# Feed-forward products of a four-part encoder trunk as seven block products in place of eight

### What is the reference?

```python
D_MODEL, SEQ, DEPTH, D_FF = 1024, 512, 2, 2816
def swiglu_ffn(h, w_gate_up, w_down):
    gu = jnp.einsum('btd,df->btf', h, w_gate_up)
    g, u = gu[..., :D_FF], gu[..., D_FF:]
    return jnp.einsum('btf,fd->btd', jax.nn.silu(g) * u, w_down)
# in trunk, for each layer i
    h = rms_norm(x, norm_ffn[i])
    x = x + swiglu_ffn(h, ffn_w_gate_up[i], ffn_w_down[i])
```

### Which lines change?

For each column block i of 128 hidden features, up and gate (over the first and the last 512 input features) are the 2x2 blocks A11 A12 / A21 A22, and the normed batches (first and last 512 features, batch 0 and 1) the blocks B11 B12 / B21 B22. The four results (up and gate for both batches) come from seven products with A11, A12, A22 and four sums S1 to S4, and B11, B21, B22 and four sums T1 to T4. P1 = A11 B11, P2 = A12 B21, P3 = S4 B22, P4 = A22 T4, P5 = S1 T1, P6 = S2 T2, P7 = S3 T3. Products that share a result accumulate in one PSUM bank, and where two results need one partial sum it is copied out in between (`snap_p1`, `snap_p5`, `snap_u2` on ScalarE; `add_c11`, `add_c12`, `add_c22` on VectorE).

POOL makes the sums of weight blocks in the raw slots (`block_sums_13`, `block_sums_24`) and half of T3 and T4. All of T1 to T4 and their high and low parts are made once, at the start of the stage.

The hidden activations are no longer kept: for each pair of column blocks seven tiles of 256 KB (four blocks and three sums; a fourth sum takes the place of one block) are stored to a tensor in DRAM, 77 stores for each layer. After the last column the down products run on their own, again seven for eight, as 42 blocks: seven passes over the hidden features, six loads of two pairs (the sixth of one). Each block loads its activations back, splits them and the weights, and a pass ends with four additions to x. POOL makes the sums of down blocks. The down weights are loaded into the room of the normed batches.

The order of the chunks in the norm ahead of attention follows the order in which the passes finish. All feed-forward code is straight; the loops are gone.

```diff
+ring = at("ring", [P, 7, 2, T], F32R, o_ring)
...
+w2 = at("w2", [P, 3, 2, 2, T], F32R, o_ring)
+a2 = at("a2", [P, 3, 2, 2, T], F32R, o_ring + 24 * K)
+raw2 = at("raw2", [P, RAW, 2, T], F32, o_raw)
+act_d = nc.dram_tensor("act_d", [2, 7, P, NPAIR, T], F32).ap()
...
+def load_gu(layer, i, gate):
...
+    elif n >= RAW:
+        prev = n - RAW - 2 * NF * layer
+        c = prev // 2
+        sp.wait_ge(f_sum, 4 * (NF * layer + c + 1))
+        if prev % 2:
+            sp.wait_ge(f_lo, split_no(layer, c, G_A22))
+        else:
+            sp.wait_ge(f_lo, max(split_no(layer, c, G_S3), split_no(layer, c, G_A12)))
...
+def store_even(layer, i):
+    j = i // 2
+    tiles = act_tiles(layer, i)
+    sp.wait_ge(act1, NF * layer + i + 1)
+    store(layer, j, "B11", tiles[1])
+    sp.wait_ge(t_1, NPAIR * layer + j + 1)
+    store(layer, j, "T1", tiles[2])
+def store_odd(layer, i):
+    j = i // 2
+    sp.wait_ge(act1, NF * layer + i + 1)
+    store(layer, j, "B21", act_y[1])
+    sp.wait_ge(act0, NF * layer + i + 1)
+    store(layer, j, "B22", act_y[0])
+    sp.wait_ge(t_3, NPAIR * layer + j + 1)
+    store(layer, j, "T3", act_tiles(layer, i - 1)[0])
+    sp.wait_ge(t_2, NPAIR * layer + j + 1)
+    store(layer, j, "T2", act_y[2])
+    sp.wait_ge(t_4, NPAIR * layer + j + 1)
+    store(layer, j, "T4", act_y[3])
...
+def load_act(layer, k):
+    name = D_ACT[k // NBLK]
+    sp.wait_ge(stored[name], 16 * (NPAIR * layer + blk(k).stop))
...
+    else:
+        sp.wait_ge(a2_lo, N_BLOCK * layer + k - 2)
+    kk = N_BLOCK * layer + k
+    sp.dma_start(raw2[:, act_slot(layer, k), 0:blk_len(k), :],
+                 act_d[layer, k // NBLK, :, blk(k), :]).then_inc(ab_in[kk % RAW], 16)
...
+    for i in range(3, NF):
+        if i + 1 < NF:
+            load_gu(layer, i + 1, 0)
+        if (i - 1) % 2 == 0:
+            store_even(layer, i - 1)
+        else:
+            store_odd(layer, i - 1)
+        if i + 1 < NF:
+            load_gu(layer, i + 1, 1)
...
+    later = [("A12", jj) for jj in range(NBLK)]
+    for jj in range(NBLK):
+        later += [("A21", jj), ("A22", jj)]
+    for k in range(3, N_BLOCK):
+        load_act(layer, k)
+        for name, jj in later[2 * (k - 3):2 * (k - 2)]:
+            load_wd(layer, name, jj)
...
+def gate_up(layer, i, k):
+    n = NF * layer + i
+    p, moving, where = {1: (G_A11, "B11", 0), 2: (G_A12, "B21", 1), 3: (G_S4, "B22", 2), 4: (G_A22, "T4", 0),
+                        5: (G_S1, "T1", 2), 6: (G_S2, "T2", 0), 7: (G_S3, "T3", 0)}[k]
+    out = g_bank[i % 2][where]
...
+    elif k == 6:
+        pe.wait_ge(s_p1, n + 1)
+    elif k == 3:
+        pe.wait_ge(s_p5, n + 1)
+    elif k == 7:
+        pe.wait_ge(s_u2, n + 1)
+    elif k == 4:
+        pe.wait_ge(c22, n + 1)
+    pe.wait_ge(f_lo, split_no(layer, i, p))
+    for j in range(4):
+        if i == 0:
+            pe.wait_ge(h_lo, 28 * layer + 4 * ("B11", "B21", "T1", "T2", "B22", "T3", "T4").index(moving) + j + 1)
+        whi, wlo = ring[:, p, 0, j * P:(j + 1) * P], ring[:, p, 1, j * P:(j + 1) * P]
+        for t, (w, m) in enumerate(three(whi, wlo, h[:, j, 0, :], h[:, j, 1, :])):
+            ins = pe.matmul(out[:, :], w, m, start=k in (1, 2, 5) and j == 0 and t == 0,
+                            stop=k in (2, 3, 4) and j == 3 and t == 2, skip_group_check=True)
+    ins.then_inc(d_p[k], 1)
...
+def down_block(layer, k):
+    q, jj = k // NBLK, k % NBLK
+    banks = d_bank[0 if q in (0, 2, 4, 6) else 1]
+    pe.wait_ge(w2_lo, N_BLOCK * layer + k + 1)
+    pe.wait_ge(a2_lo, N_BLOCK * layer + k + 1)
...
+            whi, wlo = w2[:, k % 3, f, 0, m * P:(m + 1) * P], w2[:, k % 3, f, 1, m * P:(m + 1) * P]
+            s = (k + 1) % 3
+            for t, (w, h) in enumerate(three(whi, wlo, a2[:, s, f, 0, :], a2[:, s, f, 1, :])):
+                ins = pe.matmul(banks[m][:, :], w, h, start=q in (0, 1, 3) and first and t == 0,
+                                stop=q in (1, 5, 6) and jj == NBLK - 1 and t == 2, skip_group_check=True)
+            if jj == NBLK - 1:
+                ins.then_inc(rows_done, 1)
+    if jj < NBLK - 1:
...
+    gate_up(layer, 0, 1)
+    mean_square(k, 1, bank[7])
+    gate_up(layer, 0, 2)
+    gate_up(layer, 1, 1)
+    gate_up(layer, 0, 5)
+    gate_up(layer, 1, 2)
+    gate_up(layer, 1, 5)
+    gate_up(layer, 0, 6)
+    gate_up(layer, 0, 3)
+    gate_up(layer, 1, 6)
+    gate_up(layer, 0, 7)
+    gate_up(layer, 1, 3)
+    gate_up(layer, 0, 4)
+    gate_up(layer, 1, 7)
+    gate_up(layer, 2, 1)
+    gate_up(layer, 1, 4)
+    for i in range(2, NF):
+        if i > 2:
+            gate_up(layer, i, 1)
+        gate_up(layer, i, 5)
+        gate_up(layer, i, 6)
+        gate_up(layer, i, 3)
+        gate_up(layer, i, 7)
+        gate_up(layer, i, 2)
+        gate_up(layer, i, 4)
+    for b in range(N_BLOCK):
...
+    for i in range(2, NF):
+        if i > 2:
+            silu_0(layer, i - 1)
+            w_split(layer, i, G_A22)
+            snap_p1(layer, i)
+            if i + 1 < NF:
+                w_split(layer, i + 1, G_A11)
+        snap_p5(layer, i)
+        if i + 1 < NF:
+            w_split(layer, i + 1, G_S1)
+        snap_u2(layer, i)
+        if i + 1 < NF:
+            w_split(layer, i + 1, G_S2, 2)
+        silu_1(layer, i)
+        if i + 1 < NF:
+            w_split(layer, i + 1, G_S3, 2)
...
+    nc.scalar.copy(w2[:, k % 3, 0:n, 0, :], src).then_inc(w2_hi, 1)
+    act.wait_ge(ab_in[kk % RAW], 16 * (kk // RAW + 1))
+    nc.scalar.copy(a2[:, (k + 1) % 3, 0:n, 0, :], raw2[:, act_slot(layer, k), 0:n, :]).then_inc(a2_hi, 1)
...
+def snap_u2(layer, i):
+    n, j = NF * layer + i, NPAIR * layer + i // 2
+    act.wait_ge(d_p[6], n + 1)
+    nc.scalar.copy(act_tiles(layer, i)[1][:, :], g_bank[i % 2][0][:, :]).then_inc(s_u2, 1)
...
+def pair_sums(layer, i):
+    n, t = NF * layer + i, act_tiles(layer, i)
+    dve.wait_ge(act0, n + 1)
+    dve.wait_ge(act1, n + 1)
+    if i % 2 == 0:
+        nc.vector.tensor_tensor(t[2][:, :], t[0][:, :], t[1][:, :], ALU.subtract).then_inc(t_1, 1)
+        return
+    e, j = act_tiles(layer, i - 1), NPAIR * layer + i // 2
+    nc.vector.tensor_tensor(e[0][:, :], t[0][:, :], e[0][:, :], ALU.subtract).then_inc(t_3, 1)
+    dve.wait_ge(t_1, j + 1)
+    nc.vector.tensor_tensor(t[2][:, :], t[0][:, :], e[2][:, :], ALU.subtract).then_inc(t_2, 1)
+    dve.wait_ge(t_2, j + 1)
+    nc.vector.tensor_tensor(t[3][:, :], t[1][:, :], t[2][:, :], ALU.subtract).then_inc(t_4, 1)
...
+def block_lo(layer, k):
+    q, jj, n = k // NBLK, k % NBLK, blk_len(k)
+    dve.wait_ge(w2_hi, N_BLOCK * layer + k + 1)
+    src = s2_of(jj) if q == 2 else wd[("A11", "A12", "", "A21", "A11", "A12", "A22")[q]][:, blk(k), :]
+    nc.vector.tensor_tensor(w2[:, k % 3, 0:n, 1, :], src, w2[:, k % 3, 0:n, 0, :].bitcast(F32),
+                            ALU.subtract).then_inc(w2_lo, 1)
+    dve.wait_ge(a2_hi, N_BLOCK * layer + k + 1)
+    s = (k + 1) % 3
+    nc.vector.tensor_tensor(a2[:, s, 0:n, 1, :], raw2[:, act_slot(layer, k), 0:n, :],
+                            a2[:, s, 0:n, 0, :].bitcast(F32), ALU.subtract).then_inc(a2_lo, 1)
...
+    for i in range(2, NF):
+        if i > 2:
+            hidden_0(layer, i - 1)
+            w_split(layer, i, G_A22)
+            pair_sums(layer, i - 1)
+            if i + 1 < NF:
+                w_split(layer, i + 1, G_A11)
+        if i + 1 < NF:
+            w_split(layer, i + 1, G_S1)
+        add_c12(layer, i)
+        if i + 1 < NF:
+            w_split(layer, i + 1, G_S2, 2)
+        add_c22(layer, i)
+        hidden_1(layer, i)
+        add_c11(layer, i)
+        if i + 1 < NF:
+            w_split(layer, i + 1, G_S3, 2)
...
+def block_sums_13(layer, i):
+    up, gate = up_raw(layer, i), gate_raw(layer, i)
+    unit_landed(pool, layer, i, 0)
+    unit_landed(pool, layer, i, 1)
+    pool.wait_ge(f_lo, split_no(layer, i, G_A11))
+    nc.gpsimd.tensor_tensor(out=up[:, 0:T], in0=up[:, 0:T], in1=gate[:, 0:T], op=ALU.subtract
+                            ).then_inc(f_sum, 1)
+    nc.gpsimd.tensor_tensor(out=gate[:, 0:T], in0=gate[:, 0:T], in1=gate[:, T:2 * T], op=ALU.add
+                            ).then_inc(f_sum, 1)
+def block_sums_24(layer, i):
+    up, gate = up_raw(layer, i), gate_raw(layer, i)
+    s = 4 * (NF * layer + i)
+    if i >= 1:
+        pool.wait_ge(f_lo, split_no(layer, i - 1, G_S4))
+    elif layer == 1:
+        pool.wait_ge(wo_filled, 16)
+    pool.wait_ge(f_sum, s + 1)
+    nc.gpsimd.tensor_tensor(out=s_tmp[:, 0, :], in0=gate[:, T:2 * T], in1=up[:, 0:T], op=ALU.subtract
+                            ).then_inc(f_sum, 1)
+    pool.wait_ge(f_sum, s + 3)
+    nc.gpsimd.tensor_tensor(out=s_tmp[:, 1, :], in0=up[:, T:2 * T], in1=s_tmp[:, 0, :], op=ALU.subtract
+                            ).then_inc(f_sum, 1)
...
+def swiglu(layer):
+    block_sums_13(layer, 1)
+    block_sums_24(layer, 1)
+    for j in range(4):
+        t4_full(layer, j)
+    for j in range(4):
+        t3_full(layer, j)
+    for i in range(2, NF):
+        block_sums_13(layer, i)
```

(66 more changed lines are left out.)

1195 lines of the change are left out of this document (763 added, 432 removed).

### What does the profiler show before the change?

How to read it: one execution, slowest core, us unless ns; L and a number is a source line. 1 busy time by engine, 2 the same in 40 slices (tenths; PEclk the granted TensorE clock), 3 DMA queues, 4 the chain that set the end, 5 groups by cost and what they waited for, 6 DMA issues and landing times.

```text
span 1947.0 us, 21720 instructions
## 1 busy us (share of the span) xinstructions
PE 1884.5 (97%) x8533; PEld 1548.3 (80%) x8533; DVE 913.0 (47%) x1276; ACT 530.3 (27%) x821; POOL 148.4 (8%) x123
## 2 busy tenths in 40 slices
PE   6999999999999999889898999999999999999998
PEld 5778888888888888578776787888888888888887
DVE  5834323433342244765878877532343234233424
ACT  6521111111111111443577564311111111111110
POOL 2100000000000000432224212000000000000000
PEclk9999999999999999899999999999999999999999
DMA  4112111110212011034112113211111011102102
GB/s 170 55 44 65 44 36 51 56 52 23 63 45 63 22 65 44 11 92 125 44 49 60 44 54 94 70 44 43 45 62 46 27 59 49 59 22 65 44 12 87
DMA packets 145201, 107.14 MB, mean 55 GB/s; under 512 B 4418, under 2 KB 134516, under 8 KB 145140
## 3 DMA queue, kind: packets, MB, share of 16 engines
q1 hardware_dynamic: 145140, 106.31, 18.1%
HBM read 96.86 MB, written 4.19 MB: 52 GB/s over the span
## 4 chain that ended last, share of the span: by engine, by line
PE 45%; DVE 2%; ACT 2%; issue 2%; DVEq 0%; ACTq 0%
PE bank L402 44%; DVE raw_max L1393 1%; ACT pt_hi L1052 1%; PE bank L686 1%; DVE pt_lo L1447 0%; ACT w_hi_t L771 0%; PE bank L575 0%; DVE nmax L1399 0%; DVE w_lo_t L1114 0%; ACT L967 0%; ACT tmp L957 0%; ACT prob L1019 0%; DVE tmp L1120 0%; ACT tmp L956 0%; DVE o_lo L1472 0%
## 5 line engine op out<-in xcount | busy, mean ns | idle before, releaser
L402 PE MATMUL bank<-half_hi,w_hi_t 128*128 128x512 f32 x1600 | 634.8, 397 | 17.7 <-DVE half_lo L1135 11.2
L402 PE MATMUL bank<-half_lo,w_hi_t 128*128 128x512 f32 x1600 | 627.0, 392 | 0.0
L402 PE MATMUL bank<-half_hi,w_lo_t 128*128 128x512 f32 x1600 | 626.9, 392 | 0.0
L402 PEld LDWEIGHTS bank<-half_hi,w_hi_t 128*128 128x128 f32 x1600 | 302.5, 189 | 89.9 <-DVE half_lo L1135 17.0
L1266 DVE TENSOR_TENSOR tmp<-tmp,bank 128x512 f32<-128x512 f32 x88 | 60.5, 688 | 648.1 <-PE bank L402 419.5
L402 PEld LDWEIGHTS bank<-half_hi,w_lo_t 128*128 128x128 f32 x1600 | 302.7, 189 | 63.7
L402 PEld LDWEIGHTS bank<-half_lo,w_hi_t 128*128 128x128 f32 x1600 | 302.9, 189 | 62.4 <-issue 1.4
L1279 DVE TENSOR_TENSOR x<-bank,x 128x512 f32<-128x512 f32 x352 | 237.0, 689 | 168.9 <-PE bank L402 168.9
L402 PE MATMUL bank<-act_hi,w_hi_t 128*128 128x512 f32 x704 | 277.0, 393 | 0.0
L402 PE MATMUL bank<-act_lo,w_hi_t 128*128 128x512 f32 x704 | 274.5, 390 | 0.0
L402 PE MATMUL bank<-act_hi,w_lo_t 128*128 128x512 f32 x704 | 274.3, 390 | 0.0
(11 more groups left out here) (111 smaller groups left out, 1356.0 us busy)
## 6 DMA issues: line engine op xcount, KB each, us to landing
raw<-in_ffn_w_gate_up SPq DMA_DIRECT2D x88, 512.0 KB, 4.1
raw<-in_ffn_w_down SPq DMA_DIRECT2D x44, 512.0 KB, 3.6
raw<-in_attn_w_qkv SPq DMA_DIRECT2D x24, 512.0 KB, 4.0
raw<-in_attn_w_o SPq DMA_DIRECT2D x16, 512.0 KB, 4.1
tmp<-tmp SPq DMA_DIRECT2D x80, 64.0 KB, 2.0
xin<-in_x_prompt SPq DMA_DIRECT2D x4, 512.0 KB, 4.9
xin<-in_x_sample SPq DMA_DIRECT2D x4, 512.0 KB, 10.3
out_y_prompt<-yout SPq DMA_DIRECT2D x4, 512.0 KB, 3.3
```

The costliest lines, as they stand in the source:

```text
L402: ins = pe.matmul(out, w, m, start=first and i == 0, stop=last and i == n - 1)
```

### How fast was the old version?

| | us |
|---|---|
| median of 3 runs (1950.07 to 1951.08) | 1951.06 |
| span of the profiled execution, from its first to its last instruction | 1947.0 |
| TensorE busy in it | 1884.5 |
| VectorE / ScalarE / POOL busy | 913.0 / 530.3 / 148.4 |
| moved by DMA | 107.14 MB |

### What did the forecast say?

TensorE's matmul count was taken to bound the feed-forward stages. From the 1947.0 us span: -180.3 + 36 + 44 + 20 + 1 - 11.4 - 2 = 1854.3, with 4.1 around it 1858; range 1800 to 1910.

### What happened to the run time?

Faster: a run takes 3.2% less time than it did.

The changed kernel takes 1888.03 us (median of 4 runs, 1886.25 to 1891.91) against 1951.07 of the kernel before on the same chip: a ratio of 0.9676 [0.9662, 0.9689], 63 us faster where 93 were forecast. Its profiled execution spans 1885.9 us, 61.1 under 1947.0. First the page's busy shares (columns as in the earlier trace rows), then three of its groups and one of its transfers.

The account below looks back on a forecast made before the run.

Parts of the forecast that it names:

- late rival: Down blocks: loads and POOL/VectorE turns meet, late low parts free load slots late; 1928 at worst, 1893 halfway; chance 0.17.
- Matmuls (1): Feed-forward stages: 792 fewer matmuls at 0.2276 us each, 2772 left in a layer; -180.3 us.
- Columns (2): Steady columns: gate load behind stores on SP delays the u2 copy, so P7 starts late; +36 us, bounds 0 and 70.
- Start (3): Start of each feed-forward stage: products wait for VectorE's norm, T operands and turns with POOL; +44 us, bounds 23 and 55.
- Down (4): Down blocks: VectorE's low parts take turns with POOL's 1024-wide weight sums; +20 us, bounds 0 and 40.
- far side: Down blocks: a turn's cost grows with width, a pair 3.3 us, two pairs 6.6 a block; 10 us a layer, chosen.
- near side: Down blocks: a turn costs 1.07 us whatever its width, 4.7 a block, hidden; 0 us.
- Transfers: Down blocks: 1.5 MB a block at 288 GB/s just fits; 0 us, or 25 a layer at only 200 GB/s.
- To attention (5): Step from feed-forward to attention: batch 0's norm lies beside blocks 38 to 41; -11.4 us; end after last matmul -2.
- Down part late: Down blocks: loads and POOL/VectorE turns meet, 25 + 20 us a layer instead of 10; 1928 at worst; chance 0.17.
- Transfers one by one: Columns and down blocks: each store finishes before the next starts, so loads land late; 2100 us, slower; chance 0.05.
- Covered: Columns and down part: gate load lands in time and POOL's turns cost nothing; 1802 us; chance 0.25.

Follow-up runs that it names:

- thin T3 and T4: Changed kernel with POOL's eight sums for T3 and T4 at each stage start taking one column instead of 512, results left out: 1875.96 us, single run.

### Why was the prediction right, and by what its size was off?

The direction, the mechanisms and the range held; the forecast was 30 us too low (1858 for 1888), 31.6 in spans: 16.3 and 15.8 in the two feed-forward stages, -0.5 for all the rest. That 1888 lies near the late rival's halfway value (1893) is chance, since its loads were not late. Three small slips in the working change next to nothing: 728.6 less 721.0 leaves 7.6 us of stalls and not 7.8, have the clock at 0.50 in three of the four stretches from 800 and not in half, and nine blocks at 200 GB/s lose 22 a layer and not 25. What a stage loses over its 2772 matmuls, in us, forecast and measured (the spacing in a column without gaps is 19.04 / 84 = 0.2267, so the 0.2276 of the earlier trace rows was about 5 too dear over 5544 matmuls):

| | forecast | layer 0 | layer 1 |
|---|---|---|---|
| start, to the end of column 1 | 29 and 24 | 31.5 | 24.4 |
| column 2 | 0 | 3.7 | 3.7 |
| columns 3 to 20 | 18 | 25.1 | 27.9 |
| first down block | 0.5 | 0.7 | 1.4 |
| blocks 6 to 17 | 10 | 13.9 | 11.4 |
| blocks 37 to 39 | 0 and 3 | 1.0 | 5.3 |

**Matmuls (1).** Right: 5544 remain. **Columns (2).** The mechanism was right step by step: the gate lands at t = 7.3 and 8.6 (forecast 7.3 and 8.8), P7 starts at 11.2 and 12.5 (11.2 and 12.6), most columns take 19.5 and 20.8 in turn (19.4 and 20.8), and moving the load removes all of it. The term was mis-sized, 53 in place of 36. 11.7 of the 17 come from four columns of 22.7 to 25.1 us, whose gate took 5.1 to 5.7 us from issue to landing; in three of the four TensorE's granted clock, after idle times of 2.4, 3.0 and 3.1 us, also stood at 0.50, the 1.2 GHz level, during the next product, which took 4.3 to 5.3 us and not 2.9; in the fourth it stayed at 1.00 after 3.4. The stage around one of them:

```profile
1530.00:1536.00 6.00, 6.00 (x28) 4.95 (x28) 1.16 (x2) 1.02 (x2) 0.00 (x0) 1.00 0.98 297
1536.00:1540.00 4.00, 1.45 (x7) 0.87 (x5) 0.00 (x0) 0.65 (x2) 3.23 (x3) 0.93 0.05 15
1540.00:1542.00 2.00, 1.49 (x4) 1.20 (x5) 1.63 (x2) 0.46 (x1) 1.92 (x2) 0.50 0.02 4
1542.00:1544.00 2.00, 2.00 (x6) 1.61 (x5) 0.64 (x1) 1.04 (x1) 0.18 (x1) 0.50 0.00 0
```

The sum took one landing time, 4.1, for every column (what lay beside the late ones stands in the last section). Column 2 was left out: the sum went from the start of the stage straight to steady columns, though that column still waits for the pair sums of column 1.

**Start (3).** 31.5 and 24.4 for 29 and 24, and the part that hung on POOL, which the runs put at 8.0 and 7.1 for eight of its sums where ten were priced at 10.7, held as well. The path was not quite the one described: TensorE's last wait, in the two rows of TensorE shown with T3 and T4, is for the low parts of B22, with eight products from there on, not for those of T4 with four. TensorE was by then so far behind that T3 and T4 came in time. VectorE's work from the reciprocal to the last low part of T4 took 42.9 and 42.1 us where 46 was added up, and from there 14.8 and 13.6 us of products remained, not 10.9; the two errors nearly cancel, so the close total of the start is in part luck.

**Down (4).** The far side was the right one: pairs take 3.34 us (forecast 3.3), two pairs 6.7 against 5.44. VectorE waits out nearly all of POOL's instruction; halving that instruction shows it directly. The Trainium skill, "SBUF — State Buffer", Who interferes with whom, has it so (the shared port pair is locked for the whole instruction), and the trace agrees but for 0.3 us: a low part waits 2.1 us for a sum of 2.40 and 1.0 for one of 1.29. The near side, a turn of 1.07 and 4.7 a block, is nearly what the halves then gave. The size was 25 for 20; the two sets of four additions that fall among these blocks were called hidden, but the largest gaps, 3.1 us ahead of block 8 in layer 0 and 3.3 ahead of block 14 in both, stand right behind them, and after the first of these TensorE's granted clock was 0.72 over 594 to 600 us, which made that block 1.7 us longer. In the three kernels that keep these sums and change other parts, layer 0 has no gap ahead of block 8 and these blocks lose 11.0 to 11.4 there and 11.0 to 11.9 in layer 1: 22 to 23 is the usual loss. **Transfers**, given 0, cost 0: with the halves the blocks run without a gap at 313 GB/s over 40 us.

**To attention (5).** 10.5 gained for 11.4. Behind the last matmul 7.2 remain in place of 9.8, but the transposes before it now cost three blocks 1.8 each.

**The rivals.** Down part late fell: the loads came in time, and what was lost went with POOL's sums. Transfers one by one fell: three stores are issued within 1.65 us and the gate behind them lands in 4.1. Covered was wrong for the kernel as changed; with the gate load moved and the sums in halves, which bring about its two conditions, 1809.41 was measured (column 2's order also changed) where it has 1802.

### What carries over to other kernels?

When an instruction stream saves work on the bound engine, price the first and the second column and the slowest landing, not only the steady one: loads that others wait for belong ahead of stores that wait for results. Where VectorE and POOL share a stretch, the width of POOL's instruction is what VectorE pays for each of its own, so narrow POOL instructions can be faster for the kernel although POOL itself works longer.

### What was not expected?

Some landings were late in a regular way. In the profile of the change the gate halves of the steady columns that took over 5 us from issue to landing were issued at 226.4 and 350.6 in layer 0 and at 1406.9 and 1531.0 in layer 1, in both layers 124 us apart (the last two stand in the chain shown first: 5.10 and 5.70, beside 4.1 to 4.3). The same four columns were slow in the runs with POOL's sums in halves and with thin T3 and T4; with T3 and T4 on VectorE one more was, and without most down sums three of the four and that one. In the run with the gate load moved alone the same four loads land in 4.2 to 4.3 us.

The traces point to a cause. The page lists a DMA queue that it calls instruction:

```profile
q8 instruction: 62, 1.02, 0.2%
```

Its packets are of 16 KB, take 0.9 to 1.7 us and come 25 to 35 us apart in the steady columns. In the five kernels with the gate load behind the stores, 21 of the 180 gate loads of columns 4 to 21 took over 5 us. Beside every one of the 21 such a packet had started, between 2.6 us ahead of the issue and the landing; of the 151 loads without one none took over 4.82, and eight had one and landed in 3.9 to 4.5. In the four kernels with the load ahead of the stores 23 of 144 had one beside them, and a single one took over 5 (5.1), so it seems to take the packet and the stores together. No run changed these packets, so this stays a coincidence in time and not a shown cause. The prediction took straight code to cost nothing; the page of the kernel before, with its loops, has 40 of these packets, and if they are what makes the landings late, the 11.7 us of the four slow columns are its price here.

POOL pays for the halves with time of its own: two of 512 took 4.5 us beside low parts of 1024 where one of 1024 took 3.4, and the kernel was faster all the same.
